# A core's own queries formed in the first phase of an encoder block, by fp32 products on the raw weights, instead of after the keys

## The chip, the cores and the metric

The kernel runs on all 8 cores of one Trainium2 chip (two dies of four cores). Every core runs the same program on its own share of the output rows. The metric is the device time of one launch in microseconds (us), that of the slowest core; lower is better.

## The reference, cut to what matters

One layer (DEPTH 1) of a post-norm encoder block, 2048 tokens of width 1024. Only what the change touches is written out; `adaLN` vectors come from `c`.

```python
x = layer_norm(x, ln_in_g, ln_in_b)
mod = silu(c) @ w_ada + b_ada
shift1, scale1, gate1, shift2, scale2, gate2 = split(mod, 6)
h = x * (1.0 + scale1) + shift1
sb_q, sb_k, sb_v, c_q, c_kv, k_rope = split(h @ w_in, [512, 512, 512, 384, 256, 32])
q_all = (rms_norm(c_q, q_norm_g) @ w_uq).reshape(tokens, 8, 96)
q_nope, q_rot = q_all[..., :64], q_all[..., 64:]
q_rot = apply_rope(q_rot)
kv = rms_norm(c_kv, kv_norm_g) @ w_ukv          # latent keys and values, 8 heads
...                                              # two attentions, one output projection,
x = layer_norm(alpha * x + (1 + gate1) * mix)    # then a squared-ReLU MLP of width 4096
```

## The kernel before, in words

Each core owns 256 tokens (every eighth, as two tiles of 128) but forms keys and values of all 2048 tokens itself, so no core waits for another. A float32 operand of a product is split into a high part (type fp32r) and a low part (what is left of it), and `products` (lines 105 to 107) issues three one-pass fp32r products: high by high, low by high, high by low. ACT copies the high part, POOL or DVE subtracts to get the low one. The program is a row of phases; each is a block of five instruction streams (SP issues all DMAs, in order, on one queue; ACT, POOL, DVE, PE), and a barrier of all engines stands between phases.

**phase_begin** loads the 512 tokens of group 0 (`x`, 4 tiles), normalises them (DVE moments, one `Sqrt` on ACT, factors on DVE, ACT applies them in place), and forms the first two modulation vectors in eight slices of 128 features: for each slice j a 1 MB piece of `ada_first` is loaded into a ring `ada`, DVE sums it against `silu(c)` (line 279, twice) and makes `g1`, `b1` of that slice. For each slice k of h, PE turns four 128x128 blocks of x (`turn`, line 297), ACT applies `g1` and `b1` (line 233) and copies the high part (line 235), POOL makes the low part (line 249), and PE adds twelve products of the slice to the latents of group 0 (`latents`). Key weights are split at the end of the phase.

**phase_keys** goes over four groups g of 512 tokens. Jobs 0 to 3 of a group are the latents (`LAT`, for group 0 already made), 4 to 7 stick-breaking keys (`SBK`), 8 to 11 stick-breaking values (`SBV`), 12 to 19 latent keys and values (`LATE`). Keys and values go to DRAM scratch in 512 KB stores, each kind through two buffers, so an eviction by ACT waits until the store two before it of its kind has landed. Behind the SBK and SBV jobs DVE sums the other four modulation vectors from pieces (`ada_later`) in the ring `raw`. During LATE of group g, PE turns the slices of group g+1.

After group 3 the core's own 256 tokens follow as group `OWN_G`. In LATE of group 3 their slices are turned (line 947) and their weights are brought through `raw` in ten 512 KB pieces and split (`weight_high` line 633, `weight_low` line 753). Then come 4 query jobs, 2 latent jobs of 384 columns, the RMS norm (`latent_scale`), three turns (line 1033), and the `w_uq` products: 4 pairs of heads and 2 rotary jobs. `query_high` and `query_low` write both halves of the partitions, and SP stores to `W["q"]` and `W["qr"]`. In between SP loads the keys of heads 0 and 1 and the queries of the 8 stick-breaking heads for the next phase (lines 330, 610). Then **phase_stick_breaking** (whose masks SP loads first, line 1117), **phase_latent_attention** and **phase_finish** follow; the change doesn't touch them.

## Time and profile before

| what | value |
|---|---|
| median of 3 runs | 890.35 us (889.97 to 893.87) |
| profiled execution: own time | 893.32 us |
| its span on the slowest core (core 1) | 891.8 us (cores 878.8 to 891.8) |
| busy on that core | PE 82%, DVE 61%, ACT 44%, POOL 36% |
| phase_begin | 0 to 62.3 us |
| LATE of group 3, then the own group | 337.7 to 365.1, then to 424.1 us |

The profiled execution is 2.97 us above the median of the runs. A row of the timeline reads: start in us, duration in us, engine, line of the kernel, operation, what it writes and reads, how many, and in brackets how long the engine sat idle before it and what released it. Engines are PE (TensorE matmul), DVE, ACT, POOL, SP; "SPq" rows are DMA issues. A row of the table by stretches reads: stretch, its length, busy time of each engine with the number of instructions that start in it, the granted TensorE clock as a share of 2.4 GHz, the busy share of the DMA engines, GB/s. Successive matmuls overlap, so their price is the distance between starts, not the printed duration.

### The profile page before, as it was taken

The page shows a single profiled execution, that of the slowest core. Times are in us where ns is not written, and L with a number is a line of the kernel's source. Part 1 is how long each engine was busy: PE and PEld are TensorE (multiplying, and loading weights), DVE is VectorE, ACT ScalarE, POOL GpSimd, SP SyncE. Part 2 cuts the span into 40 slices and gives each one's busy share as a digit, 9 for nine tenths or more (in the row PEclk, how much of TensorE's full clock was granted, in tenths as well). Part 3 has the DMA queues.
Part 4 walks back from the last instruction along what each step waited for, and adds up shares of the span by engine and source line. Part 5 has one row for each costly group of instructions (what it writes and reads, how often), then busy time and mean ns, then how long its engine had stood idle before and what let it go on. Part 6 is the DMA issues. An engine that isn't in the chain of part 4 may idle for free. (4 is left out here: it accounts for less than half of the span.)

```text
span 891.8 us, 13501 instructions; the slowest of 8 cores (878.8 to 891.8 us)
## 1 busy us (share of the span) xinstructions
PE 730.7 (82%) x4082; PEld 623.3 (70%) x4082; DVE 544.0 (61%) x810; ACT 394.2 (44%) x660; POOL 316.8 (36%) x214
## 2 busy tenths in 40 slices
PE   0479899999999996765687776999683998999992
PEld 0368778878878874664565565887662987999992
DVE  4979775784775654444599994776557263333326
ACT  2454251242134133443576653666533454555540
POOL 0535140121014025330395550332267593444420
PEclk9999999999999997687799988999895999999997
DMA  8965787879779477756999526360396445556501
GB/s 258 319 186 173 228 259 189 198 247 231 170 212 259 119 191 238 249 178 238 264 292 305 190 95 236 114 218 2 114 291 207 143 128 175 187 179 196 177 1 47
DMA packets 86295, 171.75 MB, mean 193 GB/s; under 512 B 4112, under 2 KB 51120, under 8 KB 83056
## 3 DMA queue, kind: packets, MB, share of 16 engines
q1 hardware_dynamic: 86224, 170.88, 63.4%
q8 instruction: 35, 0.57, 0.3%
q14 instruction: 36, 0.29, 0.2%
HBM read 129.71 MB, written 41.16 MB: 192 GB/s over the span
## 5 line engine op out<-in xcount | busy, mean ns | idle before, releaser
L1756 POOL TENSOR_TENSOR f_up_l<-f_up_raw,f_up_h 128x2048 fp32r<-128x2048 f32 x16 | 76.3, 4770 | 90.6 <-ACT f_up_h L1710 90.6
L1832 DVE TENSOR_TENSOR f_a_l<-f_act,f_a_h 128x256 fp32r<-128x256 f32 x32 | 29.4, 920 | 85.0 <-ACT f_a_h L1744 84.9
L105 PE MATMUL f_ps_u<-r_wk,f_up_h 128*128 128x256 f32 x256 | 73.4, 287 | 0.1
L106 PE MATMUL f_ps_u<-r_wk,f_up_l 128*128 128x256 f32 x256 | 73.2, 286 | 0.0
L107 PE MATMUL f_ps_u<-r_wk,f_up_h 128*128 128x256 f32 x256 | 73.2, 286 | 0.0
L1795 DVE TENSOR_TENSOR f_down_l<-r_down_raw,f_down_h 128x2048 fp32r<-128x2048 f32 x18 | 47.5, 2640 | 37.9 <-ACT f_down_h L1715 37.9
L105 PE MATMUL a_ps<-a_h_h,a_wk_h 128*128 128x512 f32 (+1 forms) x160 | 60.3, 377 | 5.6 <-POOL r_hq L757 4.6
L757 POOL TENSOR_TENSOR r_hq<-a_h_f,a_h_h 128x512 fp32r<-128x512 f32 (+1 forms) x32 | 36.3, 1147 | 80.3 <-ACT a_h_h L651 80.2
L106 PE MATMUL a_ps<-a_h_h,a_wk_l 128*128 128x512 f32 (+1 forms) x160 | 60.1, 376 | 0.0
L107 PE MATMUL a_ps<-r_hq,a_wk_h 128*128 128x512 f32 (+1 forms) x160 | 60.0, 375 | 0.0
L757 POOL TENSOR_TENSOR k_lat_l<-a_h_f,k_lat_h 128x512 fp32r<-128x512 f32 (+1 forms) x11 | 12.3, 1137 | 132.4 <-ACT k_lat_h L651 132.4
L105 PE MATMUL a_ps<-k_wv_h,a_h_h 128*128 128x512 f32 (+1 forms) x144 | 55.9, 388 | 0.0
L107 PE MATMUL a_ps<-k_wv_l,a_h_h 128*128 128x512 f32 (+1 forms) x144 | 55.3, 384 | 0.0
L106 PE MATMUL a_ps<-k_wv_h,r_hq 128*128 128x512 f32 (+1 forms) x144 | 55.3, 384 | 0.0
L105 PE MATMUL f_ps_d<-f_down_h,f_a_h 128*128 128x512 f32 x128 | 51.1, 399 | 3.7 <-DVE f_a_l L1832 3.7
L666 ACT ACTIVATE k_keys<-a_ps 64x512 fp32r<-64x512 f32 x32 | 18.9, 591 | 77.4 <-PE a_ps L107 64.7
L1715 ACT ACTIVATE f_down_h<-r_down_raw 128x2048 fp32r<-128x2048 f32 x20 | 38.3, 1913 | 33.3 <-PE f_ps_d L107 24.3
L105 PEld LDWEIGHTS f_ps_u<-r_wk,f_up_h 128*128 128x128 f32 x256 | 50.0, 195 | 1.6 <-issue 0.5
L106 PE MATMUL f_ps_d<-f_down_h,f_a_l 128*128 128x512 f32 x128 | 50.8, 397 | 0.0
L106 PEld LDWEIGHTS f_ps_u<-r_wk,f_up_l 128*128 128x128 f32 x256 | 49.9, 195 | 1.1
L107 PE MATMUL f_ps_d<-f_down_l,f_a_h 128*128 128x512 f32 x128 | 50.4, 394 | 0.0
L105 PE MATMUL a_ps<-r_wk,a_h_h 128*128 128x288 f32 x128 | 40.3, 315 | 12.0 <-POOL r_hq L249 8.6
(294 smaller groups left out, 2190.1 us busy)
## 6 DMA issues: line engine op xcount, KB each, us to landing
k_scratch<-k_keys SPq DMA_DIRECT2D x32, 512.0 KB, 5.0
a_raw<-ada_later SPq DMA_DIRECT2D x32, 512.0 KB, 5.4
v_scratch<-k_vals SPq DMA_DIRECT2D x32, 512.0 KB, 4.9
l_vpair<-v_scratch SPq DMA_DIRECT2D x8, 2048.0 KB, 10.8
f_up_raw<-w_up SPq DMA_DIRECT2D x16, 1024.0 KB, 6.3
r_down_raw<-w_down SPq DMA_DIRECT2D x16, 1024.0 KB, 5.2
a_x<-x SPq DMA_DIRECT2D x16, 512.0 KB, 9.6
b_ada<-ada_first SPq DMA_DIRECT2D x8, 1024.0 KB, 16.2
```

What stands on the lines that cost most here:

```text
L105: pe.matmul(out, wh, xh, start=first, stop=False)
L106: pe.matmul(out, wl, xh, start=False, stop=False)
L107: return pe.matmul(out, wh, xl, start=False, stop=last)
L666: nc.scalar.activation(keys[0:HD, q % 2, 0, :], ps[0:HD, j % BANKS, :], ACT.Copy)
L757: nc.gpsimd.tensor_tensor(low_of(g, k), h_f[:, read(g, k) % F_RING, 0:columns_of(g)], high_of(g, k).bitcast(F32), ALU.subtract).then_inc(t ...
L1715: nc.scalar.activation(down_h[:, i % SLOTS, :, :], down_raw[:, i % SLOTS, :, :], ACT.Copy).then_inc(down_high, 1)
L1756: nc.gpsimd.tensor_tensor(up_l[:, i % SLOTS, :, :], up_raw[:, i % SLOTS, :, :], up_h[:, i % SLOTS, :, :].bitcast(F32), ALU.subtract).then_ ...
L1795: nc.vector.tensor_tensor(down_l[:, i % SLOTS, :, :], down_raw[:, i % SLOTS, :, :], down_h[:, i % SLOTS, :, :].bitcast(F32), ALU.subtract) ...
L1832: nc.vector.tensor_tensor(a_l[:, f % 3, :], act2[:, f % 2, :], a_h[:, f % 3, :].bitcast(F32), ALU.subtract).then_inc(al_made, 1)
```

## The change

`phase_begin` now starts with the core's own 256 tokens and forms all their queries there. Only their two tiles of x are loaded at first. A new input `w_own` (the query and query-latent columns of `w_in`, laid out on the host) streams slice by slice beside the modulation pieces. For each slice PE turns two blocks, ACT makes `h_own`, and PE adds four 256-column and two 384-column products straight from the float32 tiles: no split of weights or h. Then RMS norm, turns and 24 products with raw `w_uq`. Queries are split into high and low once and stored by DMA to both halves of the partitions. Only then are the moments of group 0 taken and its slices turned. Group `OWN_G` and all its weights leave `phase_keys`; SP loads the next phase's keys and queries behind the SBV stores of group 3.

```diff
         @block.sync
+            for t in range(OT):
+                sp.dma_start(x[:, t, :], T["x_own"][t * P:(t + 1) * P, :]).then_inc(own_x_loaded, 16)
+            sp.dma_start(c_row[:, :], T["c_row"].to_broadcast([P, D])).then_inc(row_loaded, 16)
+            for k in range(ADA_SLOTS):
+                load_modulation(k)
+                load_own_weights(k)
+            sp.wait_ge(own_xhat_made, OT)
+            for t in range(OT):
+                sp.dma_start(W["xo"][t * P:(t + 1) * P, :], x[:, t, :]).then_inc(own_x_stored, 16)
+            for k in range(ADA_SLOTS, KD):
+                load_modulation(k)
+                load_own_weights(k)
...
         @block.scalar
+            for k in range(KD):
+                act.wait_ge(mod_made, k + 1)
+                act.wait_ge(own_turned, k + 1)
+                at_least(act, own_used, k - OWN_RING + 1)
+                nc.scalar.activation(h_own[:, k % OWN_RING, :], flat(own_turn_place(k)), ACT.Identity, bias=R["b1"][:, k:k + 1], scale=R["g1"][:, k:k + 1]).then_inc(own_read, 1)
...
         @block.vector
+            for b in range(ROTS):
+                dve.wait_ge(rot_high, b + 1)
+                nc.vector.tensor_tensor(q_rot[:, b, 1, :], own_lat_rot(b), q_rot[:, b, 0, :].bitcast(F32), ALU.subtract).then_inc(rot_low, 1)
+            for t in (2, 3, 0, 1):
+                dve.wait_ge(x_loaded[t], 16)
+                layer_norm_moments(nc, own, x[:, t, :], stats, moments[:, t, :])
+            norm_factors(4, 2)
...
         @block.tensor
+            def own_products(k):
+                pe.wait_ge(qc_loaded[k % QC_RING], 16 * (k // QC_RING + 1))
+                pe.wait_ge(own_read, k + 1)
+                h = h_own[:, k % OWN_RING, :]
+                weights = qc[:, k % QC_RING, :]
+                for j in range(PAIRS):
+                    pe.matmul(query_out(j), weights[:, j * P:(j + 1) * P], h, start=k == 0 and j % 2 == 0, stop=k == KD - 1, skip_group_check=True)
+                for t in range(OT):
+                    mm = pe.matmul(ps[:, LAT_BANK + t, 0:Q_RANK], h[:, t * P:(t + 1) * P], weights[:, SBW:QC], start=k == 0, stop=k == KD - 1)
+                mm.then_inc(own_used, 1)
...
 def phase_keys(nc, T, W, R, A):
-                    if last:
-                        piece(ahead + ADA + k)
+                if g == NG - 1:
+                    for i in range(2):
+                        sp.wait_ge(keys_stored[i], 16 * (g * 4 + 2))
+                    sp.wait_ge(job_done, g * JOBS + SBK)
+                    for h in range(2):
+                        load_head_keys(sp, W, R, None, h)
+                    sp.wait_ge(job_done, g * JOBS + LATE)
+                    sp.dma_start(R["hq"][:, :, :].bitcast(F32), W["q"][0:HEADS].rearrange("h p t -> p h t")).then_inc(R["q_loaded"], 16)
                 for k in range(8):
                     (store_keys if makes_keys(LATE + k) else store_values)(g, LATE + k)
-                    if last and ahead + ADA + 4 + k < EARLY:
-                        piece(ahead + ADA + 4 + k)
...
-            for m in range(4):
-                pe.wait_ge(w_low, OWN_Q + m + 1)
-                cs = slice(m * P, (m + 1) * P)
-                out = open_job(OWN_G, OQ + m)[:, 0:OWN]
...
```

On PE, in the changed kernel, these rows stand between the last slice of the own products and the first product of group 0's latents (`b_h_own`, `b_qc`: the own slice and its raw weights; `b_lat_turned`, `b_ada`: the turned latents and raw `w_uq`).

```order
L453 MATMUL a_ps<-b_h_own,b_qc 128x256 x4
L455 MATMUL a_ps<-b_qc,b_h_own 128x384 x2
L488 MATMUL a_ps_t<-r_ident,b_own_lat 128x128 x6
L460 MATMUL a_ps<-b_lat_turned,b_ada 128x256 x18
L460 MATMUL b_ps_up<-b_lat_turned,b_ada 128x256 x6
L466 MATMUL a_ps_t<-r_ident,a_x 128x128 x8
L105 MATMUL a_ps<-r_wk,a_h_h 128x288
```

Before, PE's phase began with the eight turns that are the last but one of these rows; all rows above them are new there and stand in line ahead of group 0.

On DVE, in the changed kernel, this is what lies between the last modulation slice (`r_b`) and the first moments of group 0 (`b_stats`).

```order
L400 SCALAR_TENSOR_TENSOR r_b<-r_mod,r_cols 128x1
L403 TENSOR_SCALAR b_lvar<-b_ssq 128x2
L118 RECIPROCAL b_lrstd<-b_lroot 128x2
...
L408 TENSOR_SCALAR b_own_lat<-a_ps,b_lrstd 128x384 x2
L411 TENSOR_SCALAR b_lat_turned<-a_ps_t,r_cols 128x256 x3
L375 SCALAR_TENSOR_TENSOR b_q_out<-a_ps,b_q_out 128x256 x4
...
L421 TENSOR_TENSOR a_raw<-a_raw 128x256
L425 TENSOR_TENSOR b_q_rot<-a_raw,b_q_rot 128x256 x2
L111 BN_STATS b_stats<-a_x 128x6
```

Before, the moments of all four tiles of group 0 stood ahead of the first modulation slice; now they come after the last rotary row.

On SP, in the changed kernel, this is the end of `phase_keys` (`r_wk`: keys of heads 0 and 1, 1 MB each; `r_hq`: queries, 2 MB; then the 512 KB stores of LATE), up to the branch that ends the phase.

```order
L657 DMA v_scratch<-k_vals 128x1024 x2
L520 DMA r_wk<-k_scratch 128x2048 x2
L699 DMA r_hq<-q_scratch 128x8x512
L650 DMA k_scratch<-k_keys 128x2x512
L657 DMA v_scratch<-k_vals 128x1024
L650 DMA k_scratch<-k_keys 128x2x512
L657 DMA v_scratch<-k_vals 128x1024
L650 DMA k_scratch<-k_keys 128x2x512
L657 DMA v_scratch<-k_vals 128x1024
L650 DMA k_scratch<-k_keys 128x2x512
L657 DMA v_scratch<-k_vals 128x1024
L79 UNCONDITIONAL_BRANCH
```

Before, the two loads stood behind all LATE stores and behind the first four query stores; now they stand ahead of the eight LATE stores, and nothing of the own group follows.

## Rows read from the trace of the kernel before

**Rows 1.** Table by stretches: LATE of group 3, then the own group.

```profile
337.70:365.10 27.40, 19.44 (x66) 13.78 (x66) 11.24 (x19) 14.26 (x23) 15.41 (x11) 0.69 0.73 210
365.10:424.10 59.00, 35.72 (x223) 34.31 (x221) 24.91 (x63) 19.83 (x48) 11.07 (x9) 0.78 0.63 227
```

**Rows 2.** Timeline of SP: first DMA issue of the stick-breaking phase.

```profile
424.10 0.33 SPq L1117 DMA_DIRECT2D s_w<-sb_mask  x1
```

**Rows 3.** Timeline of DVE at the begin: moments, factors, a modulation slice.

```profile
9.14 0.69 DVE L111 BATCH_NORM_STATS2 b_stats<-a_x 128x6 f32<-128x512 f32 x1 [1.80 <-DMA a_x<-x]
...
16.25 0.69 DVE L111 BATCH_NORM_STATS2 b_stats<-a_x 128x6 f32<-128x512 f32 x1 [0.17 <-DVE b_moments L113]
...
17.95 0.17 DVE L270 TENSOR_SCALAR b_var<-b_moments 128x4 f32<-128x4 f32 x1
...
21.00 1.22 DVE L279 SCALAR_TENSOR_TENSOR b_ada<-b_ada,a_c_row 128x1024 f32<-128x1024 f32 x1
...
32.10 1.22 DVE L279 SCALAR_TENSOR_TENSOR b_ada<-b_ada,a_c_row 128x1024 f32<-128x1024 f32 x1
...
35.53 1.21 DVE L279 SCALAR_TENSOR_TENSOR b_ada<-b_ada,a_c_row 128x1024 f32<-128x1024 f32 x1
```

**Rows 4.** Timeline of ACT, POOL and PE at the begin: factors applied, first turns.

```profile
18.20 1.28 ACT L216 ACT_TABLE_LOAD   x1 [6.73 <-DVE b_var L270]
...
21.83 4.63 ACT L221 ACTIVATE a_x<-a_x,b_offset,b_rstd 128x1024 f32<-128x1024 f32 x4
...
27.66 2.61 POOL L246 TENSOR_TENSOR r_wk<-b_lat_raw,r_wk 128x1152 fp32r<-128x1152 f32 x1 [2.96 <-ACT r_wk L223]
...
30.41 1.94 PE L297 MATMUL a_ps_t<-r_ident,a_x 128*128 128x128 f32 x8 [30.41 <-POOL r_wk L246]
```

**Rows 5.** Timeline of PE: latent slices of group 0, start of phase_keys.

```profile
35.74 0.58 PE L105 MATMUL a_ps<-r_wk,a_h_h 128*128 128x288 f32 x1 [3.38 <-POOL r_hq L249]
...
39.46 0.59 PE L105 MATMUL a_ps<-r_wk,a_h_h 128*128 128x288 f32 x1
...
57.09 0.37 PE L105 MATMUL a_ps<-r_wk,a_h_h 128*128 128x288 f32 x1 [1.39 <-POOL r_hq L249]
...
59.46 0.37 PE L105 MATMUL a_ps<-r_wk,a_h_h 128*128 128x288 f32 x1 [0.54 <-POOL r_hq L249]
...
62.34 0.47 PE L105 MATMUL a_ps<-a_h_h,a_wk_h 128*128 128x512 f32 x1 [1.05 <-PEq L82]
```

**Rows 6.** Table by stretches: two in which the DMA engines are full.

```profile
6.00:44.00 38.00, 8.82 (x45) 8.26 (x46) 30.52 (x59) 15.28 (x19) 11.75 (x6) 1.00 1.00 323
...
395.00:405.00 10.00, 3.38 (x13) 2.66 (x14) 2.90 (x9) 2.26 (x4) 4.39 (x4) 0.50 0.98 303
```

**Rows 7.** One line, L1853, the float32 matmuls: duration min/median/max, first and last start.

```profile
L1853 PE MATMUL f_ps_t<-r_ident,r_mod x16: 421/421/552, 636.3 to 639.6; 128*128 128x128 f32 x16
...
L1853 PE MATMUL f_ps_u<-r_ident,r_mod x16: 275/275/421, 639.8 to 641.9; 128*128 128x128 f32 x16
```

**Rows 8.** Timeline of PE: `w_uq` products of the own group after a pause.

```profile
403.37 0.55 PE L105 MATMUL a_ps<-k_lat_h,a_wk_h 128*128 128x256 f32 x1 [3.79 <-POOL k_lat_l L757]
...
408.62 0.28 PE L105 MATMUL a_ps<-k_lat_h,a_wk_h 128*128 128x256 f32 x1
408.74 0.28 PE L106 MATMUL a_ps<-k_lat_h,a_wk_l 128*128 128x256 f32 x1
```

**Rows 9.** Timeline of ACT and DVE: RMS norm of the own latents, last turn read.

```profile
392.66 0.49 ACT L694 ACTIVATE k_junk<-a_ps 128x384 f32<-128x384 f32 x1 [1.41 <-PE a_ps L107]
...
399.76 0.48 DVE L795 TENSOR_SCALAR a_h_f<-a_ps_t,r_cols 128x256 f32<-128x256 f32 x1 [0.56 <-PE a_ps_t L1033]
```

**Rows 10.** Timeline of DVE: low part of one rotary job.

```profile
416.84 0.42 DVE L934 TENSOR_TENSOR k_vals<-k_junk,k_vals 128x256 fp32r<-128x256 f32 x1 [0.78 <-ACT k_vals L747]
```

**Rows 11.** Timeline of PE: the rotary turn of group 3.

```profile
326.33 0.60 PE L961 MATMUL a_ps_t<-r_ident,k_lat 128*32 128x128 f32 x4 [1.25 <-DVE a_h_f L795]
```

**Rows 12.** The page's part 6: issues, KB each, us to landing.

```profile
v_scratch<-k_vals SPq DMA_DIRECT2D x32, 512.0 KB, 4.9
```

More of the change, by code:

```diff
@@ new lines, in store_pair @@
+            def store_pair(j):
+                for half in range(2):
+                    head = 2 * j + half
+                    for copy in range(2):
+                        sp.dma_start(W["q"][head, copy * HD:(copy + 1) * HD, :], q_out[half * HD:(half + 1) * HD, j, :, :].rearrange("p a b -> p (a b)").bitcast(F32)).then_inc(q_stored, 16)
+            sp.dma_start(cols[:, :], T["cols"]).then_inc(const_loaded, 16)
+            sp.dma_start(R["ident"][:, :], T["ident"]).then_inc(const_loaded, 16)
@@ new lines, in _ @@
+            for k in range(ADA_SLOTS, KD):
+                load_modulation(k)
+                load_own_weights(k)
+            sp.dma_start(table_own[:, :, :], T["rope_own"]).then_inc(table_loaded, 16)
+            load_x(2)
+            load_x(3)
+            for k in range(KQ):
+                sp.wait_ge(mod_made, ADA_SLOTS + k // 2 + 1)
+                sp.dma_start(up_weights(k), T["w_uq"][k * P:(k + 1) * P, :]).then_inc(up_loaded, 16)
+            sp.wait_ge(own_turned, KD)
+            sp.wait_ge(own_x_stored, 16 * OT)
@@ L204, in _ @@
                 sp.dma_start(key_weights(i), key_columns(T, i)).then_inc(k_loaded[i], 16)
+            for j in range(PAIRS):
+                sp.wait_ge(q_low, j + 1)
+                store_pair(j)
+            for b in range(ROTS):
+                sp.wait_ge(rot_low, b + 1)
+                for part in range(2):
+                    sp.dma_start(W["qr"][part, b * P:(b + 1) * P, :], q_rot[:, b, part, :].bitcast(F32)).then_inc(q_stored, 16)
+            for j in range(PAIRS, 2 * PAIRS):
+                sp.wait_ge(q_low, j + 1)
+                store_pair(j)
@@ new lines, in _ @@
+            act.wait_ge(lvar_made, 1)
+            nc.scalar.activation(lroot[:, 0:OT], lvar[:, 0:OT], ACT.Sqrt).then_inc(lroot_made, 1)
+            for j in range(PAIRS):
+                nc.scalar.activation(q_out[:, j, 0, :], query_out(j), ACT.Copy).then_inc(q_high, 1)
+            for b in range(ROTS):
+                act.wait_ge(rot_made, b + 1)
+                nc.scalar.activation(q_rot[:, b, 0, :], own_lat_rot(b), ACT.Copy).then_inc(rot_high, 1)
+            for j in range(PAIRS):
+                act.wait_ge(up_done, ROTS + (j | 1) + 1)
+                nc.scalar.activation(q_out[:, PAIRS + j, 0, :], pair_out(j), ACT.Copy, scale=-MLA_SCALE).then_inc(q_high, 1)
@@ L650, in slice_high @@
                     act.wait_ge(job_done, g * JOBS)
[L651 removed]
+                nc.scalar.activation(high_of(g, k), h_f[:, read(g, k) % F_RING, :], ACT.Copy).then_inc(turn_high, 1)
             def rotary_high(g):
@@ L673, in value_high @@
                 nc.scalar.activation(vals[:, r % 2, :, 0:HD], ps[:, j % BANKS, :].rearrange("p (h n) -> p h n", h=HEADS), ACT.Copy).then_inc(job_high, 1)
-            def query_high(j):
-                q = pair_slot(OWN_G, j)
-                act.wait_ge(job_done, OWN_G * JOBS + j + 1)
-                if j < OLAT:
-                    act.wait_ge(keys_stored[q % 2], 16 * (q // 2))
-                to = queries_at(j)
-                scale = 1.0 if j < OLAT else -MLA_SCALE
-                for half in range(2):
-                    rows = slice(half * HD, (half + 1) * HD)
-                    other = slice((1 - half) * HD, (2 - half) * HD)
-                    nc.scalar.activation(to[other, half, 0:OWN], ps[rows, j % BANKS, 0:OWN], ACT.Copy, scale=scale)
-                    out = nc.scalar.activation(to[rows, half, 0:OWN], ps[rows, j % BANKS, 0:OWN], ACT.Copy, scale=scale)
-                out.then_inc(job_high, 1)
             def squares(g, j, t, width):
@@ L880, in _ @@
                         layer_norm_moments(nc, own, x[:, t, :], stats, moments[:, t, :])
-                own.step(nc.vector.tensor_scalar(var[:, :], moments[:, :, 1], LN_EPS, None, ALU.add))
-                dve.sem_inc(var_made, 1)
+                if tiles:
+                    own.step(nc.vector.tensor_scalar(var[:, :], moments[:, :, 1], LN_EPS, None, ALU.add))
+                    dve.sem_inc(var_made, 1)
                 for j in range(SBV, LATE):
```

463 lines of the change are left out of this document (183 added, 280 removed).

## The prediction, as it went on record before the changed kernel was run

> **What bounds the kernel now.** I read the stretches first, then the ends of the two phases that the change touches, then the rows of each step. The change works at two places, and both decide directly when the next phase starts, because a barrier stands behind each.
>
> The tail: from the start of LATE of group 3 at 337.7 to the first DMA issue of the stick-breaking phase at 424.1 lie 86.4 us [rows 1, 2]. In LATE, PE is busy for 19.4 of 27.4 us and in the own group for 35.7 of 59, at a granted clock of 0.69 and 0.78 of full speed [rows 1]: a stage of waits and small products, not one that fills PE.
>
> The head: `phase_keys` starts on PE at 62.34 [rows 5]. Until then the DMA engines are full: 38 us at a busy share of 1.00 and 323 GB/s [rows 6]. The reader is to see that this stretch has idle PE (8.8 of 38 us busy) but no idle DMA. What is added there hides under the modulation only as far as PE goes; each added byte lengthens the stream.
>
> **What it removes.** The tail loses the own group and its ten weight pieces, 86.4 us less what LATE still needs. PE alone needs 8 jobs of 6 products of 512 columns. But SP now puts 4.2 MB of loads (two heads' keys, 1.05 MB each, and 2.1 MB of queries) ahead of the eight 0.52 MB stores of LATE, on one in-order queue. So: the last SBV job is read by ACT and DVE about 2 us after 337.7 (estimate), its store and the loads are 4.7 MB, at 313 GB/s (between the two full stretches, 303 and 323 [rows 6]) 15.0 us, to 354.7. Each kind has two buffers, so the fifth to eighth eviction waits for the first to fourth store to land: four stores are 2.1 MB, 6.7 us, to 361.4. Eviction and low part of the last job take 2 us, its store lands 4.9 us after issue [rows 12], and the barrier takes 1.0, as PE waited for it at 62.34 [rows 5]: 369.3. The tail becomes 31.6 us and gains 54.8. Bounds: 20 us if the stores pass between the loads (11 us of PE, 2, 4.9, and the barrier), 34 if the queue moves 280 GB/s.
>
> A second gain: at 326.33 PE waits 1.25 us for DVE [rows 11], which stood behind the moments of the own tiles among others; they are gone. I take 1.2 (0 to 1.25).
>
> **What it adds at the head**, in order of the chain, from the start of the span:
> - The own tiles land as the first did, at 9.14; a tile's moments take 1.7 us (16.25 to 17.95), the factors 3.05 (17.95 to 21.00), the `c_row` product as long as one sum, 1.22 [rows 3]. The first modulation slice starts at 17.
> - DVE makes a slice in 3.43 us (32.10 to 35.53 [rows 3]), so eight would end at 44.4. The stream is slower: up to the last modulation piece stand 0.1 MB of constants, 1.05 of own x, 0.52 of `c_row`, 8 x 1.05 of modulation, 7 x 0.46 of own weights and 1.05 of stored x, 14.3 MB; at 323 GB/s [rows 6] 44.3 us, from about 5 us on (an estimate from the landing at 9.14) to 49. The last slice ends at 52.4.
> - Seven of eight own-product slices lie beside this stream; the last doesn't. Its price: the eight float32 matmuls of a gate at L1853 give 16 records, starting 0.22 us apart at the low clock level (1.2 GHz) and 0.14 at the high one [rows 7], so 128 columns cost 0.28, and 256 cost 0.56 if the columns set it; the floor is two one-pass records of 256 columns at 0.12 [rows 8], 0.24. I take 0.5, near the measured end, since L1853 is the same kind of matmul and only part of its 0.28 need grow with columns. A slice has 1792 columns, seven times 256: 3.5 us (1.7 to 3.9). With 0.8 for `h_own` (estimate): 56.7.
> - Norm, scaling and three turns: 7.6 us, from 392.66 to 400.24 before [rows 9]: 64.3.
> - The `w_uq` products: the rotary twelve stand first. PE has then been nearly idle, and after such a pause it ran 5.2 us at the low level (403.37 to 408.62 [rows 8]). There a 256-column matmul costs 0.89 by L1853, so six go by, and six more at 0.5: 8.3 us, to 72.6. The other twelve lie beside DVE's work.
> - Rotary: three DVE operations of 0.42, ACT's copy in 0.78 and the low part [rows 10], 2.7 with waits (estimate): 75.3. Behind it on DVE stand the moments of group 0. They could run earlier by their data, but DVE is in order.
> - Moments 4 x 1.7, then factors 1.8 (3.05 less the table load of 1.28 [rows 3, 4], which `Sqrt` doesn't need a second time): 83.9. From ACT's applying the factors to PE's first turn 8.6 us (21.83 to 30.41 [rows 4]), through the split of the second half of the latent weights: 92.5.
> - To the first latent product 5.3 (30.41 to 35.74 [rows 4, 5]), one slice at the low level 3.7 (35.74 to 39.46), six at 2.4 (57.09 to 59.46), and from the last one to `phase_keys` 2.9 (59.46 to 62.34 [rows 5]): 118.8.
>
> The head grows by 118.8 - 62.3 = 56.5. Query stores (4.2 MB in 32 issues) lie on SP between the key weights and the value weights; the value weights wait for the last turn, near 110, by which time SP has been through them. They cost nothing while that holds; if not, each issue left over costs some 0.33 us, as the one in [rows 2].
>
> Sum: +56.5 - 54.8 - 1.2 = +0.5. Against the profiled execution's 893.3 us the forecast is 893.8; the runs' median (890.35) lies 3.0 below that execution, so on their scale it is 890.85, or **891**: no change that can be told.
>
> On the float32 price the Trainium skill ("FP8 and Floating Point Precision", TensorE Precision Notes) says that a true float32 product takes four passes through the array. By that, four times the one-pass 0.12 is 0.48 for 256 columns, and the head would be 0.3 us shorter than by my 0.5; by L1853's 0.28 for 128 columns taken whole it would be 0.8 longer. No row here has a float32 product of 256 columns.
>
> **The rivals.** A measurement of this kernel can tell about 0.5%, 4.5 us, from no change.
>
> *Faster: the stores don't wait for the loads.* If the eight stores mix into the loads, or the loads finish sooner, the tail is 20 to 26 us instead of 31.6: 6 to 12 us gained, 879 to 885. For it: a store of 512 KB lands in 4.9 us in the median, in stretches that are busy too [rows 12]. Against it: one queue. Chance 0.17.
>
> *Faster: the head is shorter.* Either the stream keeps up with DVE (44.4 instead of 52.4: 883; it would need 14.3 MB in some 36 us, 397 GB/s, where the full stretches have 323 and 303 [rows 6]), chance 0.08; or the float32 products cost near the floor of 0.24 (1.8 us on the last slice and about 3 on the first twelve: 886), chance 0.09.
>
> *Slower: the clock.* The stream brings a slice every 1.51 MB / 323 GB/s = 4.7 us, with 3.5 us of products: bursts with pauses. Should PE drop to 1.2 GHz in them, the last slice takes 6.2 us (+2.7), all twelve rotary products 0.89 (+2.4), and the six latent slices the 3.7 of the first instead of 2.4 (+7.8): +13, 904. It decides from the point where the low level holds in more than the first slice of the latents and the first six of the `w_uq` products. Against it: at the low level a slice of own products needs 6.2 us, more than 4.7, so PE would work without pause, and after 5.2 us without pause it rose before [rows 8]. Chance 0.13. The Trainium skill ("TensorE: Matmul & The Clock Gate", HAM oscillation — how this bites in real kernels) describes just such bursts that wait for data and start each one slow; the gap at 395 to 405 with a granted clock of 0.50 [rows 6] agrees with it.
>
> *Slower: the ring couples the stream to PE.* From the fifth slice on, SP waits for own products of four slices before, and the next modulation piece stands behind that wait. If the first products run at 1.2 GHz, pieces are issued late and the stream has holes: 5 to 9 us, 896 to 900. By the sum the first products end near 27 us, when the queue still holds three pieces, so it should not bite. Chance 0.11.
>
> The change not doing what it says is part of the forecast: only seven slices of products hide under the modulation, and everything from 52.4 to 83.9 is serial.
>
> **How the numbers follow.** Forecast within 0.5% of the 890.35 of before, 886 to 895: chance 0.42. Faster 0.17 + 0.08 + 0.09 = 0.34; slower 0.13 + 0.11 = 0.24. The range of 879 to 902 leaves out the far ends of the first rival and of the clock rival, about 0.2 in all.
>
> **What would show it right or wrong.** Right: `phase_keys` starts on PE near 119, its groups take as long as before, and from the start of LATE of group 3 to the stick-breaking phase pass about 32 us, in which ACT waits for stores from the fifth job on. In the head the modulation sums should wait for DMA from the fifth slice on and end near 52; own products of a slice should take 3.5 us at the high clock level; DVE should start the moments of group 0 near 75. Wrong: a tail near 20; a head under 110 or over 128; modulation sums that don't wait; records of the own products spaced as at 1.2 GHz late in the stream; or groups 0 to 2 changing their length, for which I have no term.

## The result, and the profile after

The changed kernel is slower: 906.33 us (median of 4 runs, 903.99 to 910.53) against 890.16 us (887.16 to 893.87), a ratio of 1.0172 with an interval of 1.0138 to 1.0206. Unaltered, it was run in two more sets, on two different chips and beside the kernel before each time: 1.0201 (1.0154 to 1.0248) and 1.0149 (1.0118 to 1.0180). The forecast was 891 us, no change. In 6 of its 15 executions, the profiled one among them (and in 9 of 43 of the kernel before), two or more neighbouring cores ran at a lower granted clock for a long stretch (a mean of 0.92 or less over the execution); the other nine have a median of 903.99, the other 34 of before 891.1, and means over cores below leave those cores out.

The cores of the profiled execution, first the span and then the mean granted clock:

```profile
core 0: 895.1 us, clock 0.932
core 1: 887.5 us, clock 0.931
core 2: 895.4 us, clock 0.932
core 3: 888.7 us, clock 0.932
core 4: 897.0 us, clock 0.935
core 5: 891.8 us, clock 0.930
core 6: 904.5 us, clock 0.904
core 7: 909.0 us, clock 0.905
```

Two things stand in these rows. Core 1, which was the slowest before with 891.8 us and on which the forecast was worked out, is now the fastest, 4.3 us shorter than it was. And cores 6 and 7 lie behind the rest. Table by stretches, PE's first 109 us of latents and keys on core 1 and on core 7 (columns as in [rows 1]):

```profile
core 1: us, PE busy (x) PEld busy (x) DVE busy (x) ACT busy (x) POOL busy (x), PEclk, DMA share, GB/s
105.80:214.70 108.90, 102.59 (x536) 86.80 (x535) 75.47 (x122) 45.69 (x80) 32.27 (x20) 1.00 0.63 207
...
core 7: us, PE busy (x) PEld busy (x) DVE busy (x) ACT busy (x) POOL busy (x), PEclk, DMA share, GB/s
105.80:214.70 108.90, 104.08 (x503) 90.30 (x502) 64.46 (x100) 45.13 (x78) 34.71 (x22) 0.81 0.61 191
```

In the same time core 7 starts 503 matmuls and core 1 starts 536. Cores 6 and 7 took some 14 us longer (a mean of 906.8 against the 892.6 of the other six), 8 of them in the groups (279.9 against 271.6).

The stages, worked out from the traces as means over cores (before: two profiles of 8 cores; after: cores 0 to 5 of this profile and all 8 of each of the two control runs below). The head ends with the first product of `phase_keys`, the groups with ACT's last SBV eviction of group 3, the tail with the first DMA issue of the stick-breaking phase:

| stage, us | before, core 1 (base of the forecast) | before, mean of 16 cores | after, as forecast | after, mean of 22 cores |
|---|---|---|---|---|
| head | 62.3 | 60.7 | 118.8 | 122.3 |
| groups | 277.1 | 273.2 | 305.8 with the tail | 271.8 |
| tail | 84.7 | 82.6 | | 32.1 |
| the three later phases | 467.7 | 467.4 | 467.7 | 467.6 |
| span | 891.8 | 884.0 | 892.3 | 893.8 |

The spans of the last two columns differ by only 1.5 us, and that is luck: the head came out 3.5 us longer than forecast, groups and tail together 1.9 shorter (303.9), because the forecast column still carries the long groups of core 1. What the change costs is the difference of the two columns of means: 61.6 us more head, 50.5 less tail, 1.4 less in the groups, in all +9.8 us, where the forecast had +0.5.

The begin on DVE, core 1 (answers to [rows 3]): first, fifth, sixth and eighth modulation slice, the end of the last one, the first moments of group 0.

```profile
16.98 1.23 DVE L394 SCALAR_TENSOR_TENSOR b_ada<-b_ada,a_c_row 128x1024 f32<-128x1024 f32 x1 [0.17 <-DVE a_c_row L388]
...
36.00 1.23 DVE L394 SCALAR_TENSOR_TENSOR b_ada<-b_ada,a_c_row 128x1024 f32<-128x1024 f32 x1 [5.38 <-DMA b_ada<-ada_first]
...
40.39 1.22 DVE L394 SCALAR_TENSOR_TENSOR b_ada<-b_ada,a_c_row 128x1024 f32<-128x1024 f32 x1 [1.18 <-DMA b_ada<-ada_first]
...
49.60 1.22 DVE L394 SCALAR_TENSOR_TENSOR b_ada<-b_ada,a_c_row 128x1024 f32<-128x1024 f32 x1 [1.63 <-DMA b_ada<-ada_first]
...
52.60 0.22 DVE L400 SCALAR_TENSOR_TENSOR r_b<-r_mod,r_cols 128x1 f32<-128x1 f32 x1
...
74.38 0.69 DVE L111 BATCH_NORM_STATS2 b_stats<-a_x 128x6 f32<-128x512 f32 x1
```

As forecast, the sums wait for DMA from the fifth slice on, and the moments of group 0 come at 74.4, behind the rotary work. PE on the same core (answers to [rows 4, 5, 8]): the last own slice, the norm's turns, the `w_uq` products, the turns of group 0, the first latent slices, `phase_keys`.

```profile
53.73 1.96 PE L453 MATMUL a_ps<-b_h_own,b_qc 128*128 128x256 f32 x8 [1.31 <-ACT b_h_own L316]
55.53 1.45 PE L455 MATMUL a_ps<-b_qc,b_h_own 128*128 128x384 f32 x4
61.53 0.63 PE L488 MATMUL a_ps_t<-r_ident,b_own_lat 128*128 128x128 f32 x4 [4.55 <-DVE b_own_lat L408]
...
64.09 10.54 PE L460 MATMUL a_ps<-b_lat_turned,b_ada 128*128 128x256 f32 x36 [0.74 <-DVE b_lat_turned L411]
74.46 2.75 PE L460 MATMUL b_ps_up<-b_lat_turned,b_ada 128*128 128x256 f32 x12
92.09 1.94 PE L466 MATMUL a_ps_t<-r_ident,a_x 128*128 128x128 f32 x8 [14.88 <-POOL r_wk L355]
...
99.99 0.38 PE L105 MATMUL a_ps<-r_wk,a_h_h 128*128 128x288 f32 x1
...
103.38 0.37 PE L105 MATMUL a_ps<-r_wk,a_h_h 128*128 128x288 f32 x1 [1.11 <-POOL r_hq L358]
...
105.51 0.37 PE L105 MATMUL a_ps<-r_wk,a_h_h 128*128 128x288 f32 x1
...
114.30 0.37 PE L105 MATMUL a_ps<-r_wk,a_h_h 128*128 128x288 f32 x1 [1.02 <-POOL r_hq L358]
...
116.66 0.37 PE L105 MATMUL a_ps<-r_wk,a_h_h 128*128 128x288 f32 x1 [0.54 <-POOL r_hq L358]
...
119.68 0.47 PE L105 MATMUL a_ps<-a_h_h,a_wk_h 128*128 128x512 f32 x1 [1.19 <-PEq L82]
```

A float32 matmul shows as two records here, so x8 are the four products of the code. The row to look at is the one with 14.88 us in brackets: PE is done with the own queries at 77.2 and stands until 92.1. The releaser named is POOL's low part of the latent weights, the last link; the moments on DVE at 74.4 are the first.

The tail on ACT, core 1: the fourth LATE eviction, the fifth and the seventh. The wait of 14.54 us is that for the first store, which stands behind the loads of keys and queries.

```profile
396.10 0.60 ACT L747 ACTIVATE k_vals<-a_ps 128x512 fp32r<-128x512 f32 x1 [0.16 <-PE a_ps L107]
411.24 0.59 ACT L740 ACTIVATE k_keys<-a_ps 64x512 fp32r<-64x512 f32 x1 [14.54 <-DMA k_scratch<-k_keys]
...
413.40 0.59 ACT L740 ACTIVATE k_keys<-a_ps 64x512 fp32r<-64x512 f32 x1 [0.34 <-DMA k_scratch<-k_keys]
```

LATE of group 3 starts on PE at 390.34 and the first DMA of the next phase (answers to [rows 2]) at 422.51: 32.2 us, 31.6 forecast.

```profile
390.34 0.39 PE L105 MATMUL a_ps<-k_lat_h,k_wu_h 128*128 128x512 f32 x1
```

```profile
422.51 0.34 SPq L1068 DMA_DIRECT2D s_w<-sb_mask  x1
```

### The profile page after: what moved, and what is told of

Same layout as the page of the kernel before. It is cut to its first block and busy times, and to the rows that moved or that the text cites. A ratio compares the mean times of both kernels' runs of the same rounds, so it can differ in the third digit from the quotient of the medians.

```text
span 909.0 us, 13196 instructions; the slowest of 8 cores (887.5 to 909.0 us)
## 1 busy us (share of the span) xinstructions
PE 747.8 (82%) x4010; PEld 630.4 (69%) x4010; DVE 513.1 (56%) x775; ACT 376.9 (41%) x625; POOL 278.3 (31%) x193
## 5 line engine op out<-in xcount | busy, mean ns | idle before, releaser
L1707 POOL TENSOR_TENSOR f_up_l<-f_up_raw,f_up_h 128x2048 fp32r<-128x2048 f32 x16 | 74.8, 4672 | 92.5 <-ACT f_up_h L1661 92.5
L105 PE MATMUL a_ps<-a_h_h,a_wk_h 128*128 128x512 f32 x128 | 51.5, 402 | 1.2 <-PEq L82 1.2
L791 POOL TENSOR_TENSOR r_hq<-a_h_f,a_h_h 128x512 fp32r<-128x512 f32 x24 | 30.6, 1285 | 70.2 <-ACT a_h_h L725 70.0
L105 PE MATMUL a_ps<-k_wv_h,a_h_h 128*128 128x512 f32 x128 | 51.9, 406 | 0.0
L106 PE MATMUL a_ps<-a_h_h,a_wk_l 128*128 128x512 f32 x128 | 51.4, 402 | 0.0
L107 PE MATMUL a_ps<-r_hq,a_wk_h 128*128 128x512 f32 x128 | 51.4, 402 | 0.0
L107 PE MATMUL a_ps<-k_wv_l,a_h_h 128*128 128x512 f32 x128 | 51.3, 401 | 0.0
L106 PE MATMUL a_ps<-k_wv_h,r_hq 128*128 128x512 f32 x128 | 51.3, 401 | 0.0
L105 PEld LDWEIGHTS f_ps_u<-r_wk,f_up_h 128*128 128x128 f32 x256 | 49.8, 195 | 1.6 <-issue 0.5
L791 POOL TENSOR_TENSOR k_lat_l<-a_h_f,k_lat_h 128x512 fp32r<-128x512 f32 x8 | 10.2, 1292 | 131.7 <-ACT k_lat_h L725 131.7
L107 PEld LDWEIGHTS f_ps_u<-r_wk,f_up_h 128*128 128x128 f32 x256 | 49.7, 194 | 0.0
```

The lines of the kernel that those rows point to most:

```text
L105: pe.matmul(out, wh, xh, start=first, stop=False)
L106: pe.matmul(out, wl, xh, start=False, stop=False)
L107: return pe.matmul(out, wh, xl, start=False, stop=last)
L791: nc.gpsimd.tensor_tensor(low_of(g, k), h_f[:, read(g, k) % F_RING, :], high_of(g, k).bitcast(F32), ALU.subtract).then_inc(turn_low, 1)
L1707: nc.gpsimd.tensor_tensor(up_l[:, i % SLOTS, :, :], up_raw[:, i % SLOTS, :, :], up_h[:, i % SLOTS, :, :].bitcast(F32), ALU.subtract).then_ ...
```

## The experiments

All times beside a run of the kernel before on the same chip; stages are means over the cores of the profile. "Control" is the changed kernel itself: its head is 122.3 and its tail 32.1 in the table above.

**Control, twice, and the kernel before once more.** No edit.

> The changed kernel once more, unaltered, with its own profile. Theory 1 (the steps were forecast about right for one core; what was missed is which core is slowest, and a granted clock of 0.81 on two cores in the first profile, 56 to 215 us): phase_keys starts on PE at 118 to 124 on every core whose clock is 1.00 in 105 to 215, the slowest core takes 900 to 908, and where a core shows 0.81 again it is among the slowest, by 8 to 15 us over the others. Theory 2 (the head is longer than forecast on all cores, by the stream and by float32 products at the low level): phase_keys starts above 122 on nearly all cores, clock or not.

908.67 us (901.79 to 913.83), ratio 1.0201 (1.0154 to 1.0248). `phase_keys` starts at 119.3 to 123.4 (mean 121.7), and no core of this profile shows 0.81: the mean core still takes 892.8 us. Theory 1 holds for the steps, and in the three other executions in which a pair of cores shows about 0.90 the slowest core is one of that pair. But this clock is not the change's cost: in a profile without it the kernel is as slow. Theory 2 asked for more than 122 on nearly all cores; four of eight show it.

> The changed kernel unaltered, for more runs and one more profile. Theory 1: in runs in which no pair of cores shows a lower mean clock the slowest core takes 900 to 906 and the mean core 893 to 896; a pair of cores near 0.905 in 4 to 6 of 10 runs, and those runs 5 to 10 us later. If these runs are as rare as in the kernel before (9 of 32), the 0.81 clock has nothing to do with the change and the median falls to about 904.

903.51 us (900.09 to 932.24), ratio 1.0149 (1.0118 to 1.0180). No run shows a pair of cores near 0.905 (one shows a whole die near 0.84); the other five have a mean core of 895.4 and a median of 901.5, and the kernel before has 889.85 on this chip. So the 0.81 clock explains the profiled execution's last 12 us (897.0 to 909.0) and some 2 us of the first median (906.33 against 903.99), and not the change's cost.

> The kernel before, unaltered, for a second profile of it. The forecast took its base (head 62.3, from LATE of group 3 to the next phase 86.4) from the slowest core of one profile. If that core was slowest because both happened to be long there, the mean core of this profile again has a head of about 61 and a tail of about 85, the slowest core need not have the longest of both, and the mean core's span is 883 to 886. If not, the slowest core here too has a head above 62 and a tail above 86.

889.34 us. The mean core has a head of 60.4 and a span of 882.6, and from LATE of group 3 to the next phase 82.3 us pass: all three a little less than expected. Cores 3 and 7 of this profile:

```profile
core 3: 885.8 us, clock 0.945
...
core 7: 887.8 us, clock 0.932
```

Core 3 has the longest head (62.5), core 7 the longest tail (84.3) and the longest span. Core 1, the base of the forecast, took 879.7 here, 12.1 us less than in the first profile. Its head is 59.1 us, and 82.7 pass from the start of LATE of group 3 to the next phase:

```profile
59.10 0.47 PE L105 MATMUL a_ps<-a_h_h,a_wk_h 128*128 128x512 f32 x1 [1.05 <-PEq L82]
```

```profile
331.37 0.38 PE L947 MATMUL a_ps_t<-r_ident,a_x 128*128 128x128 f32 x2
```

```profile
414.05 0.33 SPq L1117 DMA_DIRECT2D s_w<-sb_mask  x1
```

The forecast had 62.3 and 86.4 for these two. Being the slowest belongs to the execution (and perhaps the chip), not to the core.

**One-pass own products.** POOL copies each weight slice to fp32r, `h_own` is fp32r.

```diff
+                nc.gpsimd.tensor_copy(qc_r[:, 0, :], qc[:, k % QC_RING, :]).then_inc(qc_rounded, 1)
...
-                weights = qc[:, k % QC_RING, :]
+                weights = qc_r[:, 0, :]
```

> The eight own-product slices run as one-pass fp32r products on weights that POOL copies to fp32r (this drops the low parts: the queries are less exact; the w_uq products stay float32). Float32 price as read from the first profile (3.3 us a slice): the last slice shrinks from 3.3 to about 0.9 us, phase_keys starts 2 to 3 us earlier on undisturbed cores, total 2 to 4 us less than the control. If the 0.81 clock comes from the dense float32 products that end near 57, no core shows it and the slowest core gains 8 to 12 us more. Rival: the 0.81 clock has another cause and shows on a pair of cores here too, or PE, less busy, runs the norm turns and w_uq products at 1.2 GHz and gives 3 to 5 us back.

903.86 us (897.65 to 909.54), ratio 1.0116 (1.0023 to 1.0209); head 120.3, 2.0 less. The last slice on core 1 takes 1.8 us instead of 3.3, not 0.9:

```profile
54.49 1.19 PE L459 MATMUL a_ps<-b_h_own,b_qc_r 128*128 128x256 f32 x4 [3.40 <-ACT b_h_own L318]
55.48 0.84 PE L461 MATMUL a_ps<-b_qc_r,b_h_own 128*128 128x384 f32 x2
```

The starts of these products lie 0.21 us apart for 256 columns, which is one column per cycle at 1.2 GHz; in [rows 8] they lie 0.12 apart. By this spacing PE was at the low level here, which took back 0.9 of the 2.4 us. (The spacing is all there is: the rows of this stretch give a granted clock of 1.00, because the profile has no record of this core's clock before 69.5 us.) Pairs of cores near 0.91 show in two of its four runs, so the float32 own products are not needed for that.

**Moments early.** On DVE, moments and factors move ahead of the rotary rows; ACT follows.

```diff
+            for t in (2, 3):
+                dve.wait_ge(x_loaded[t], 16)
+                layer_norm_moments(nc, own, x[:, t, :], stats, moments[:, t, :])
             dve.wait_ge(squared, OT)
...
+            for t in (0, 1):
+                dve.wait_ge(x_loaded[t], 16)
+                layer_norm_moments(nc, own, x[:, t, :], stats, moments[:, t, :])
+            norm_factors(4, 2)
             dve.wait_ge(table_loaded, 16)
             for b in range(ROTS):
...
-            for t in (2, 3, 0, 1):
-                dve.wait_ge(x_loaded[t], 16)
-                layer_norm_moments(nc, own, x[:, t, :], stats, moments[:, t, :])
-            norm_factors(4, 2)
...
```

> Moments and factors of group 0 are taken before the rotary work (tiles 2 and 3 ahead of the RMS norm, tiles 0 and 1 behind the turned latents), and ACT applies them and splits the latent weights before the rotary copies. Serial theory: in the changed kernel PE stands from the last w_uq product (77.2) to the first turn of group 0 (92.1) behind these moments; here PE goes from the w_uq products to the turns at once, phase_keys starts at 104 to 108 instead of 119 to 123, total 12 to 16 us less than the control (890 to 894). Rival: the latent weights (landing at 66) and their split on POOL (2.6 us twice) or the later rotary products end last in its place: gain 4 to 8.

896.95 us (887.27 to 910.49), ratio 1.0027 (0.9988 to 1.0066): no difference to the kernel before can be told any more. PE's pause shrinks from 14.88 to 1.11 us, but the head (110.2) is 2 us longer than the expected range. SP says why (core 0):

```profile
78.70 1.07 PE L469 MATMUL a_ps_t<-r_ident,a_x 128*128 128x128 f32 x8 [1.11 <-ACT a_x L332]
```

```profile
80.56 10.96 SPq L244 DMA_DIRECT2D q_scratch<-b_q_out  x16
91.63 3.67 SPq L284 DMA_DIRECT2D qr_scratch<-b_q_rot  x4
95.40 10.05 SPq L244 DMA_DIRECT2D q_scratch<-b_q_out  x16
105.55 2.10 SPq L290 DMA_DIRECT2D a_x<-w_in  x4
108.77 0.34 SPq L664 DMA_DIRECT2D k_table<-rope_keys  x1
```

36 query stores take 24.9 us to issue, 0.69 each, and the value weights and the barrier stand behind them: `phase_keys` starts 4.4 us after the last latent product (mean of 8 cores), where it is 1.5 in the control. The forecast had priced an issue at 0.33 and named the condition under which it counts; with the pause gone it counts.

**Keys early.** The loads of the keys of heads 0 and 1 move ahead of the SBV stores of group 3.

```diff
+                if g == NG - 1:
...
+                    for h in range(2):
+                        load_head_keys(sp, W, R, None, h)
                 for k in range(4):
                     if k == 2:
...
-                    for h in range(2):
-                        load_head_keys(sp, W, R, None, h)
```

> The loads of the keys of heads 0 and 1 (2.1 MB) stand ahead of the four SBV stores of group 3 instead of behind them; the queries' load stays. If LATE's stores wait in the queue behind 4.2 MB of loads, as forecast, the wait of ACT in LATE of group 3 (16.0 us on the slowest core) shrinks by 2.1 MB at 313 GB/s, 6.7 us, and the total by 5 to 7. Rival: the SBV stores become late by the same time and PE waits for their buffers in SBV of group 3, or the tail is bound by something else: gain 0 to 2.

898.39 us (894.55 to 905.76), ratio 1.0086 (1.0046 to 1.0125). The tail falls from 32.1 to 26.3. On core 1 ACT now waits 8.41 us where it waited 14.54:

```profile
407.75 0.59 ACT L741 ACTIVATE k_keys<-a_ps 64x512 fp32r<-64x512 f32 x1 [8.41 <-DMA k_scratch<-k_keys]
```

6.1 us for 2.1 MB, near the 6.7 of the queue theory. The rival falls: the groups take 271.6, no longer than in the control (271.8).

**Store of the own x later**, behind the last modulation piece.

```diff
-            sp.wait_ge(own_xhat_made, OT)
-            for t in range(OT):
-                sp.dma_start(W["xo"][t * P:(t + 1) * P, :], x[:, t, :]).then_inc(own_x_stored, 16)
...
             sp.dma_start(table_own[:, :, :], T["rope_own"]).then_inc(table_loaded, 16)
+            sp.wait_ge(own_xhat_made, OT)
+            for t in range(OT):
+                sp.dma_start(W["xo"][t * P:(t + 1) * P, :], x[:, t, :]).then_inc(own_x_stored, 16)
```

> The store of the own x (1.05 MB) is issued behind the last modulation piece instead of ahead of the fifth. Stream theory (the modulation sums wait for bytes): the last modulation piece lands 3.3 us earlier (1.05 MB at 323 GB/s), the sums end at about 51 instead of 54 (mean of the control's cores), phase_keys starts 3 us earlier than the control's 121.7. Rival (the ring: SP waits for own products of four slices before): the sums end within 1 us of the control's.

928.84 us (907.93 to 930.70), which doesn't measure the edit: in each of the three executions one die had a mean granted clock of 0.85 to 0.91. So it is read from the head in its profile, on cores 0 to 5, since cores 6 and 7 ran at 0.81 there: the sums end 3.9 us earlier than the control's and `phase_keys` starts at 119.3, 3.0 earlier. Bytes, not the ring.

**Two turns ahead** in the loop over group 0's slices.

```diff
-            for k in range(KD + AHEAD):
+            for k in range(KD + TURNS_AHEAD):
...
-                if k >= AHEAD:
-                    latents(k - AHEAD)
+                if k >= TURNS_AHEAD:
+                    latents(k - TURNS_AHEAD)
```

> PE turns two slices of group 0 ahead of the latents instead of one. Theory: in the changed kernel a latent slice takes 2.9 us because PE, ACT and POOL pass one slice round (a turn, 0.8 + 0.6 on ACT, 1.3 on POOL, the products); two ahead, PE sets the pace with about 2.1 us (12 products at 0.133 and four turns), so from the first latent product to phase_keys pass 17 to 19 us instead of 23.3. Rival: the 1.2 GHz level of the first slices or SP's value weight loads end last: 21 to 23 us.

904.93 us in one run, a time in which these 5 us don't show; cores 0 and 4 took 278 us for the groups, where the others took 271 to 273. From the first latent product to `phase_keys` pass 18.6 us (mean of 8 cores) instead of 23.6; the head is 118.6, though its stream ends 0.8 later than the control's. The second to fourth latent slice on core 1:

```profile
100.85 0.38 PE L105 MATMUL a_ps<-r_wk,a_h_h 128*128 128x288 f32 x1
...
102.89 0.38 PE L105 MATMUL a_ps<-r_wk,a_h_h 128*128 128x288 f32 x1
...
104.91 0.38 PE L105 MATMUL a_ps<-r_wk,a_h_h 128*128 128x288 f32 x1
```

2.03 us a slice and no wait, where the changed kernel has 3.4 and 2.1 by turns, with POOL as releaser of the long ones.

**All of the begin together**: early moments, later store, two turns ahead, and the first sixteen query stores ahead of the third key weight piece.

```diff
                 if i == EARLY_LOW:
+                    for j in range(PAIRS):
+                        sp.wait_ge(q_low, j + 1)
+                        store_pair(j)
                     sp.wait_ge(rot_low, ROTS)
...
-            for j in range(PAIRS):
-                sp.wait_ge(q_low, j + 1)
-                store_pair(j)
```

> Early moments, the later store of the own x and two turns ahead together; and SP stores the first four pairs of queries ahead of the third key weight piece instead of behind it, since with early moments alone the phase ended with SP's issues (32 stores of 0.65 us from 80.6 on, phase end 4.3 us after the last latent product). If the terms add (15 for the pause of PE, 3 for the stream, 5 for the slices), phase_keys starts at 96 to 101. Rival: SP's stores still end last: 103 to 106.

887.06 us in one run, in which cores 4 to 7 showed 0.81 for most of the time between 645 and 804 us; head 103.1. The terms don't add in full: the first turn comes at 80.0 instead of 94.5 and the slices save 4.6. The stream ends at 50.9, 4.1 earlier than the control's, but the factors of group 0 are ready at 74.8, as with early moments alone. What eats the gain is two things: the first moments of group 0 wait 3.7 us for their tile, whose load stands behind the stored x (the RMS norm starts 1.7 us later for it), and the factors take 5.8 us, where they took 3.5 with early moments alone and 1.8 in the control (the last section shows one such case). The head lies in the rival's range, but not by the rival's cause: `phase_keys` starts 1.5 us after the last latent product, so SP's stores no longer end last.

**With early keys too.**

> The reordered begin and the early key loads together. By the sum 20 to 25 us from the head and 6 from the tail, against the control's runs without a 0.81 clock (905): 874 to 880, which is 1.3 to 2% faster than the kernel before. Runs in which a pair of cores shows 0.81 come 8 to 15 us later. Rival: the loads of the tail and the value weights collide and the gain stays under 20: 885 or more, no faster than before.

879.92 us (875.21 to 906.90), ratio 0.9872 (0.9829 to 0.9916) against the kernel before. Head 103.5, tail 26.5, mean core 868.6. It beats both kernels.

**The same, queries loaded last**, behind the eight LATE stores.

```diff
-                if g == NG - 1:
-                    sp.wait_ge(job_done, g * JOBS + LATE)
-                    sp.dma_start(R["hq"][:, :, :].bitcast(F32), W["q"][0:HEADS].rearrange("h p t -> p h t")).then_inc(R["q_loaded"], 16)
                 for k in range(8):
                     (store_keys if makes_keys(LATE + k) else store_values)(g, LATE + k)
+                if g == NG - 1:
+                    sp.wait_ge(job_done, g * JOBS + LATE)
+                    sp.dma_start(R["hq"][:, :, :].bitcast(F32), W["q"][0:HEADS].rearrange("h p t -> p h t")).then_inc(R["q_loaded"], 16)
```

> The reordered version with early key loads, and the queries' load (2.1 MB) behind the eight LATE stores of group 3 instead of ahead of them. Queue theory: from the last SBV eviction to the stick-breaking phase pass 19 to 20 us instead of 26.4 (6.7 less), of which the next phase gives back some 2 us, since its first product needs these queries and its masks, queued behind them: total 3 to 5 less than the version before it (880). Rival: the stick-breaking phase's first products wait for the whole load: no gain in total.

875.81 us (872.41 to 877.69), ratio 0.9836 (0.9808 to 0.9864). The tail is 22.3, 4.2 less (6.7 expected), and the later phases take 472.6 instead of 466.9, 5.7 more: the next phase gives it all back, as the rival has it. The mean core (867.6 against 868.6) owes its 1.0 us to a head that is 2.3 shorter in this profile, from another chip. The two versions can't be told apart.

**PE kept busy in the head's waits** by turns of the identity that nobody reads.

```diff
+            for i in range(24):
+                pe.transpose(ps_t[:, 1, i % 4, :], R["ident"][:, :], R["ident"][:, :])
             pe.wait_ge(own_lat_made, OT)
...
+            for i in range(100):
+                pe.transpose(ps_t[:, 1, i % 4, :], R["ident"][:, :], R["ident"][:, :])
             pe.wait_ge(xhat_made, 4)
```

> The changed kernel with 24 turns of the identity between the own products and the norm's turns and 100 behind the w_uq products, which nobody reads: PE has work in the two waits of the head. Question: what does the 1.2 GHz level cost in the head. By the rows of the control (low from about 62 to 69, inside the first w_uq products, and from 79 to 100, inside the first turns and latent slice) it costs 4 to 5 us: phase_keys starts 4 to 5 us earlier, at 116 to 118 in the mean of the undisturbed cores. Rival (the clock rival of the prediction, worth 13 if the low level holds through products, latents and last slice): 8 us or more. Rival (the waits hide it): under 2 us. If PE's dense work in the head brings on the 0.81 clock, more runs than the control's show it.

902.15 us (898.48 to 905.52), ratio 1.0136 (1.0102 to 1.0169); the second control, on the same chip, has 903.51. On cores 4 to 7 the head is 120.9 against that control's 123.2. Core 5:

```profile
76.57 11.70 PE L500 MATMUL a_ps_t<-r_ident 128*128 128x128 f32 x100
91.64 1.94 PE L466 MATMUL a_ps_t<-r_ident,a_x 128*128 128x128 f32 x8 [3.37 <-POOL r_wk L355]
```

```profile
92.00:104.00 12.00, 9.40 (x47) 8.81 (x46) 0.00 (x0) 5.04 (x8) 3.82 (x3) 0.60 0.62 143
```

It is half a test: the idle turns ended 3.4 us early, and the clock fell all the same (0.60 in the second row) while PE waited for the first slices. Of the 2.3 us, 1.8 had been gained when the own products ended, ahead of the first idle turn, mostly by a stream that ended 1.5 us earlier; from there to `phase_keys` it is 62.4 us against 62.9. So no gain by the idle turns is shown, and the second rival (under 2 us) fits best; the 13 of the clock rival are out for this cover. More runs at 0.81 than the control's don't show.

## Why the prediction was wrong, point by point

**The sum, which is the step that failed.** "Sum: +56.5 - 54.8 - 1.2 = +0.5. Against the profiled execution's 893.3 us": on the mean core it measured +9.8, so 9.3 us were missing. Two faults share them about equally.

The larger is what the sum takes away. The 62.3 us of the head and the 86.4 of the tail (from the start of LATE of group 3) were read on the slowest core of one execution, and both had come out long on it: the mean of 16 cores before is 60.7 and 83.1. These 4.9 us were subtracted though the mean core never spent them; the same core 1 spent 59.1 and 82.7 in the second profile. Of the 7.8 us by which core 1 lay above the mean core (884.0), this is the part that matters; another 2.6 lay in the groups, which the change keeps, and which therefore stand on both sides of the sum.

The rest is what it adds: the new head was forecast 3.5 us too short (118.8 against 122.3) and the new tail 0.8 (31.6 against 32.4). With the means as base the same terms give 118.8 - 60.7 + 31.6 - 83.1 - 1.2 = +5.4, still 4.4 short.

From the mean core to the time of a launch: the slowest core lies 6.9 us above the mean core in the executions without a lower clock, 5.8 before. Over those executions the mean core takes +11.3 (895.2 against 883.8) and the medians differ by 12.9. The first comparison's 16 has besides two of its four executions with the 0.81 clock, and few executions.

**The head**, step by step (us from the start of the span, mean of 22 cores):

| step | forecast | measured |
|---|---|---|
| last modulation slice ends | 52.4 | 55.0 |
| last own product ends | 56.7 | 59.5 |
| latents normed and turned | 64.3 | 66.6 |
| rotary low parts done | 75.3 | 76.9 |
| factors of group 0 | 83.9 | 85.6 |
| first turn of group 0 | 92.5 | 94.5 |
| first latent product | 97.8 | 98.7 |
| `phase_keys` | 118.8 | 122.3 |

Two terms were mis-sized, each by 2.6 us; the other steps gave 1.7 back. The stream: the last piece is used from 51.8 on average, not from 49 (on core 1 the sums end at 52.8, near the forecast). Its 323 GB/s were those of core 1, too: from 6 to 44 us of the changed kernel 11 of the 22 cores move 325 to 332 GB/s, and their sums end at 53.9 on average, the other 11 move 304 to 312, and theirs end at 56.1. What splits the cores so, no run here shows. And the latent slices: 23.6 us from the first product to `phase_keys`, not 21.0. The 2.4 us a slice were read in [rows 5] between the last two slices, behind which no turn stands any more. After, the last two are 2.36 apart as well (114.30 to 116.66), but before them slices start 3.4 and 2.1 us apart by turns (99.99, 103.38, 105.51): a round through PE, ACT and POOL, with one turn ahead, of 2.8 on average. Two turns ahead removed it and confirmed the reading. The other steps were right within 1.2 us each, the float32 price among them: records 0.22 us apart, two for 256 columns, make 0.44 to 0.45, and a slice 3.3 us (forecast 3.5). The Trainium skill ("FP8 and Floating Point Precision", TensorE Precision Notes) says that a true float32 product takes four passes; the trace agrees, as four times 256 columns at one column per cycle of 2.4 GHz is 0.43 (an estimate).

**The tail's new length** was right: 32.2 against 31.6 on core 1, with the wait where it was put. Early keys showed that the stores wait behind the loads (6.1 us less for 2.1 MB less), so the first faster rival (stores between the loads) is out.

**The other rivals.** Slower by the clock: the level did fall, on core 1 from 38 to 45 us, which the stream hides, from 62 to 69 and from 79 to 100, but the forecast already held most of that; beyond it, 4 of 22 cores ran their last own slice in 4.7 to 4.9 instead of 3.3 us. Slower by the ring: out, by the later store. Faster by a shorter head: out. The prediction said of the moments that "They could run earlier by their data, but DVE is in order": that was the very place, worth 14 us of PE's time. The groups became 1.4 us shorter (271.8 against 273.2), of which 1.2 were forecast.

**What stays open.** What makes two neighbouring cores slow down, and whether own products in the head make it likelier, these runs don't settle. It came often on two chips and rarely on a third. On the two, 27 of 45 executions of versions with own products in the head show a pair of cores with a mean clock of 0.92 or less, and 8 of 32 of the kernel before: a hint that the change makes it likelier, with the cause open.

## What to carry to other kernels

When a change replaces a long stretch by another, read both what is taken away and what comes in its place as means over all cores, and add the slowest core's distance from the mean at the end: the slowest core of one execution is slow by accident in some of the stretches that one is about to subtract. Then compare stage by stage, since a span can come near its forecast by errors that cancel. When work is put at the head of a phase, look at what the in-order engines then do in line behind it: here, moving four moments up on DVE was worth 12 us of the head, as much as the whole loss, and then SP's stores were next.

## What the runs showed of the hardware

The granted clock has a third value here. Cores 6 and 7 of the first profile ran at 0.81 together between 56 and 215 us, apart from stretches at 0.50 up to 106, while cores 4 and 5 of the same die showed 1.00 and 0.50 alone. On another chip all four cores of a die took it for 15 us at a time, here core 1 of the second control:

```profile
138.00:153.10 15.10, 15.10 (x60) 12.52 (x59) 13.94 (x19) 4.33 (x7) 7.07 (x4) 0.81 0.47 174
```

The Trainium skill ("TensorE: Matmul & The Clock Gate", Seeing it yourself) tells of a limiter that takes a whole die to 13/16 of the clock. The value agrees (0.81); the extent doesn't, since in the first profile it was two cores of four.

DVE and POOL got in each other's way in the reordered begin. Core 1 of the version with early keys:

```profile
68.14 2.07 DVE L366 TENSOR_SCALAR b_var<-b_moments 128x4 f32<-128x4 f32 x1
70.61 0.18 DVE L118 RECIPROCAL b_rstd<-b_root 128x4 f32<-128x4 f32 x1 [0.40 <-ACT b_root L329]
70.89 1.88 DVE L119 TENSOR_TENSOR b_tmp<-b_rstd 128x4 f32<-128x4 f32 x1
```

```profile
67.55 5.21 POOL L355 TENSOR_TENSOR r_wk<-b_lat_raw,r_wk 128x1152 fp32r<-128x1152 f32 x2 [66.29 <-ACT r_wk L301]
```

Operations on four columns, 0.17 us in [rows 3], took 2.07 and 1.88 and ended at 70.2 and 72.8, when the first and the second of POOL's two subtractions ended (2.6 us each, from 67.55); the reciprocal between them did not wait. The Trainium skill ("Advanced Engine Details and Errata", Mode Summary) has it that VectorE's second SBUF port is shared with GpSimd, and that GpSimd's instructions and VectorE's two-port instructions block each other. The trace agrees as far as the blocking goes; that section gives TENSOR_TENSOR no two-port mode, and it waited as well. These 3.6 us are on the path to the first turn of group 0; no run here took them away.
